# Stick-breaking scores from the 64 rows of each head, in place of zero-padded queries of 128 rows

## The chip, the cores and the metric

The kernel runs as one program on the 8 cores of one Trainium2 chip. The metric is the device time of the slowest core, in microseconds (us). Lower is better. The cores exchange nothing in the part that is changed: each computes the whole first layer for all 1024 tokens by itself and then its own 128 tokens of the second.

## The reference

A hybrid layer (three mixers side by side) is followed by a second layer. The change touches one of the three mixers, stick-breaking attention, with 4 heads of 64 channels over 1024 tokens:

```python
def stickbreak_branch(q, k, v):
    ...
    def block(args):
        qb, n = args
        z = jnp.einsum('bhqd,bhsd->bhqs', qb, kh).astype(jnp.float32) * (S_DH ** -0.5)
        tpos = n * S_BLOCK + jnp.arange(S_BLOCK)
        strict = kpos[None, :] < tpos[:, None]
        log_keep = jnp.where(strict, jax.nn.log_sigmoid(-z), 0.0)
        suffix = lax.cumsum(log_keep, axis=log_keep.ndim - 1, reverse=True) - log_keep
        a = jnp.where(strict, jnp.exp(jax.nn.log_sigmoid(z) + suffix), 0.0)
        return jnp.einsum('bhqs,bhsd->bhqd', a.astype(vh.dtype), vh)
```

Beside it, in the same stage of the kernel, runs the sliding-window attention (`swa_branch`: 6 heads of 64 channels, softmax over the last 128 keys).

## The kernel before

The program is a row of blocks with a barrier of all engines after each. One block, the attention stage, holds both attentions; the mixer before it (mLSTM) and the output projection after it are blocks of their own, so what this stage wins or loses, the kernel does.

The stage works in units. A unit `u` of stick-breaking is one head for one tile of 128 queries: `n = u // 4` is the tile (0 to 7), `h = u % 4` the head, 32 units in all. A unit of tile n has 128(n+1) keys, so units grow from 128 to 1024 keys. A unit `m` of the sliding window is a pair of heads of one tile, 24 units in all. Step `i` of each engine's loop handles stick unit i and window unit i at different ages; after step 26 only stick units are left. Each engine has its own order, written out by hand:

- TensorE (PE), step i: transposes of stick weights i-2 (L889; in two parts from 5 key blocks on, with a copy of part one by ScalarE between them), window scores i (L868), window transposes (L879), window outputs (L903), stick outputs i-3 (L916), and at the end stick scores of unit i+1: the earlier keys in pieces of 512 (L853), the tile's own keys (L857) and the additive mask as identity times mask (L858).
- ScalarE (ACT), step i: |z| of unit i (L957, waits for the scores), the copy of transposed weights (L976), exp and log (L962, L964), window exps (L947), weights (L969).
- VectorE (DVE), step i: window results (L1001, L1006), window bias and maxima (L1021, L1024), copies (L1033), and for stick unit i: L1041, the running sum L1043 and L1046, which frees the scores' PSUM banks.
- GpSimd (POOL), for each tile: the padded queries of L821, and then, two tiles behind, four operations on the mLSTM result (L828 to L835).
- SyncE issues three loads at the start of the stage: the alibi table and two halves of the sinks, for which VectorE's first instruction (L1050) waits.

Two heads of 64 channels share a column of 128 partitions in `sq` (queries) and `sk` (keys). Before, GpSimd writes for each head a tile of 128 rows in which the other head's half is multiplied by 0 (`half`), and TensorE contracts over all 128 rows. The scores have two pairs of PSUM banks, taken in turn: unit u waits for L1046 of unit u-2.

Of the kernel before, what the change touches and what calls it, by code (L numbers as in the profile page):

```python
# [13 lines left out]
ALU = mybir.AluOpType  # L14
# [6 lines left out]
P = 128  # L21
D = 1024
KT = D // P
T = 1024
# [5 lines left out]
AH, AKV, AD, AW = 6, 2, 64, 384  # L30
SH_, SD, SW = 4, 64, 256
OFF = dict(mu=0, mv=384, mi=768, mf=772, mz=776, aq=1160, ak=1544, av=1672, az=1800,
           sq=2184, sk=2440, sv=2696, sz=2952)
# [53 lines left out]
def build(nc, a, out):  # L87
# [4 lines left out]
    def at(name, offset, *shape, parts=P, dtype=F32):  # L92

        return nc.alloc_sbuf_tensor_at(name, [parts, *shape], dtype, offset=SBUF_BASE + 4 * offset)
# [37 lines left out]
    with ctx:  # L132
        ctx.enter_context(nc.allow_non_contiguous_dma(reason="a few per-channel columns"))
        ps = ctx.enter_context(nc.psum_tensor("ps", [P, 8, 512], F32))
# [23 lines left out]
        half = col[:, 498:500]  # L158
# [181 lines left out]
        aq = at("aq_T", 42544, 3, T)  # L340
        ak = at("ak_T", 45616, 2, T)
        sq = at("sq_T", 48688, 2, T)
        sk = at("sk_T", 50736, 2, T)
# [236 lines left out]
        for s in range(TT):  # L580
            t0 = P * s
            while t0 < T:
                w = min(512, T - t0)
# [183 lines left out]
        sb_T = at("stick_T", 6656, 2, TT, P)  # L767
        pT = at("swa_probs_T", 8704, 2, 4, P)

        sq_pad = [at(f"stick_q_padded{h}", 12800 + T * h, T) for h in range(SH_)]  # L770
        aq_pad = [at(f"swa_q_padded{h}", f, T) for h, f in enumerate((16896, 17920, 18944, 19968, 20992, 25088))]

        PAIRS = AH // 2
# [8 lines left out]
        st_z, st_ln, st_vec, st_log, st_exp, st_tr, st_copied, st_pv, st_out, e_act = (  # L782
            sem(f"st_{n}") for n in ("z", "ln", "vec", "log", "exp", "tr", "copied", "pv", "out", "act"))
        padded, pool_vec = sem("padded"), sem("pool_vec")
        PADS = SH_ + AH
        NM, NU = TT * PAIRS, TT * SH_
        with nc.Block() as block:
            def scores(u):
# [25 lines left out]
            @block.gpsimd  # L814
            def _(pool):
                def pad_queries(n):
                    rows = slice(P * n, P * (n + 1))
                    for pads, q in ((sq_pad, sq), (aq_pad, aq)):
                        for h, pad in enumerate(pads):
                            e = h % 2  # L820
                            nc.gpsimd.tensor_scalar(pad[:, rows], q[:, h // 2, rows], half[:, e:e + 1], None,  # L821
                                                    ALU.mult).then_inc(padded, 1)

                def cell_result(n):

                    ht = h_m[:, n]
                    rows_of = ht.rearrange("p h e -> p (h e)")
                    nc.gpsimd.tensor_tensor(ht, ht, ms_m[:, MH * n:MH * (n + 1)].unsqueeze(2).to_broadcast([P, MH, MD]),  # L828
                                            ALU.mult).then_inc(pool_vec, 1)
                    pool.wait_ge(pool_vec, 3 * n + 1)  # L830
                    nc.gpsimd.tensor_tensor(rows_of, rows_of, hn_g[:, :], ALU.mult).then_inc(pool_vec, 1)
                    pool.wait_ge(pool_vec, 3 * n + 2)
                    nc.gpsimd.tensor_tensor(rows_of, rows_of, cuT[:, n, :], ALU.add).then_inc(pool_vec, 1)
                    pool.wait_ge(pool_vec, 3 * n + 3)
                    nc.gpsimd.tensor_tensor(g_all[:, n, 0:MW], g_all[:, n, 0:MW], rows_of, ALU.mult)  # L835

                for n in range(TT + 2):
                    if n < TT:
                        pad_queries(n)
                    if n >= 2:  # L840
                        cell_result(n - 2)

            @block.tensor
            def _(pe):
                def stick_scores(u):
                    n, h = u // SH_, u % SH_
                    pe.wait_ge(padded, PADS * n + SH_)
                    if u >= 2:
                        pe.wait_ge(st_log, u - 1)
                    q = sq_pad[h][:, P * n:P * (n + 1)]  # L850
                    for c in range(0, P * n, 512):
                        w = min(512, P * n - c)
                        nc.tensor.matmul(ps[:, 2 * (u % 2) + c // 512, 0:w], q, sk[:, h // 2, c:c + w], start=True, stop=True)  # L853


                    own_keys = ps[:, 2 * (u % 2) + n // 4, P * (n % 4):P * (n % 4 + 1)]
                    nc.tensor.matmul(own_keys, q, sk[:, h // 2, P * n:P * (n + 1)], start=True, stop=False)  # L857
                    nc.tensor.matmul(own_keys, ident, nstrict, start=False, stop=True).then_inc(st_z, 1)  # L858

                def swa_scores(m):  # L860
                    n, j = m // PAIRS, m % PAIRS
                    pe.wait_ge(padded, PADS * (n + 1))
                    if m:
                        pe.wait_ge(swa_bias, m)
                    lo = P * (n - 1) if n else 0
                    for e in range(2):
                        h = 2 * j + e
                        mm = nc.tensor.matmul(ps[:, 4, 256 * e + P * key_blocks(n)[0]:256 * (e + 1)],  # L868
                                              aq_pad[h][:, P * n:P * (n + 1)],
                                              ak[:, 0 if h // 3 == e else 1, lo:P * (n + 1)], start=True, stop=True)  # L870
                    mm.then_inc(swa_qk, 1)

                def swa_transposes(m):
                    pe.wait_ge(swa_exp, m + 1)
                    if m:
                        pe.wait_ge(swa_pT, m)
                    for e in range(2):
                        for b in key_blocks(m // PAIRS):
                            tr = nc.tensor.transpose(ps[:, 5, 256 * e + P * b:256 * e + P * (b + 1)],  # L879
                                                     probs[:, m % 2, e, P * b:P * (b + 1)], ident)  # L880
                    tr.then_inc(swa_tr, 1)

                def stick_transposes(u, g):
                    s0, s1 = parts(u)[g]
                    pe.wait_ge(st_exp, u + 1)
                    if u or g:
                        pe.wait_ge(st_copied, parts_before(u) + g)
                    for s in range(s0, s1):
                        tr = nc.tensor.transpose(ps[:, 6, P * (s - s0):P * (s - s0 + 1)],  # L889
                                                 sb_b[:, u % 3, P * s:P * (s + 1)], ident)  # L890
                    tr.then_inc(st_tr, 1)

                def swa_outputs(m):
                    n, j = m // PAIRS, m % PAIRS
                    pe.wait_ge(swa_pT, m + 1)
                    if m:
                        pe.wait_ge(swa_out, m)
                    if m >= SH_:
                        pe.wait_ge(st_out, m // SH_)
                    for e in range(2):  # L900
                        kv = (2 * j + e) // 3
                        for b in key_blocks(n):
                            mm = nc.tensor.matmul(swa_out_ps[:, AD * e:AD * (e + 1)], pT[:, m % 2, 2 * e + b, :],  # L903
                                                  avsv[:, n - 1 + b, AD * kv:AD * (kv + 1)],
                                                  start=(b == key_blocks(n)[0]), stop=(b == 1))
                    mm.then_inc(swa_pv, 1)

                def stick_outputs(u):
                    n, h = u // SH_, u % SH_
                    pe.wait_ge(st_copied, parts_before(u + 1))  # L910
                    if u:
                        pe.wait_ge(swa_out, min(u, NM))
                    if h == 0 and n:
                        pe.wait_ge(st_out, n)
                    for s in range(n + 1):
                        mm = nc.tensor.matmul(ps[:, 7, SD * h:SD * (h + 1)], sb_T[:, u % 2, s, :],  # L916
                                              avsv[:, s, P + SD * h:P + SD * (h + 1)], start=(s == 0), stop=(s == n))
                    mm.then_inc(st_pv, 1)

                stick_scores(0)  # L920
                for i in range(NU + 3):
                    if 2 <= i < NU + 2:
                        stick_transposes(i - 2, 0)
                    if i < NM:
                        swa_scores(i)
                    if 2 <= i < NU + 2 and len(parts(i - 2)) > 1:
                        stick_transposes(i - 2, 1)
                    if 2 <= i < NM + 2:
                        swa_transposes(i - 2)
                    if 3 <= i < NM + 3:  # L930
                        swa_outputs(i - 3)
                    if i >= 3:
                        stick_outputs(i - 3)
                    if i + 1 < NU:
                        stick_scores(i + 1)
# [1273 lines left out]
```

## Time and profile before

| | |
|---|---|
| median of 3 runs | 1355.74 us (1350.14 to 1367.04) |
| profiled execution, span of its slowest core (0) | 1342.3 us |
| spans of its 8 cores | 1324.5 to 1342.3 us |
| TensorE busy / VectorE / ScalarE / GpSimd | 88% / 49% / 30% / 16% of the span |
| the attention stage | 519.5 to 707.9 us of the span |

The profile reports the span from the first instruction to the last; the profiled execution's own time is not reported beside it. The lowest of the three runs lies 7.8 us above the span and the median 13.4 us: this is what lies around the span, together with the spread between executions.

### The profile page before, as it was taken

What the parts mean: (1) busy time and instruction counts of PE and PEld (TensorE: products, weight loads), DVE (VectorE), ACT (ScalarE), POOL (GpSimd) and SP (SyncE); (2) the same over time, 40 slices, a digit from 0 to 9 for tenths busy, and PEclk for the clock granted to TensorE, in tenths of its full rate; (3) what the DMA queues carried; (4) which work ended last, traced back from release to release, by engine and by line L of the source; (5) the groups of instructions that cost most, each with busy time, mean ns of one, the idle gap of its engine ahead of it and who ended that gap; (6) DMA issues with size and microseconds to landing.
All of it is one profiled execution on the core that took longest, in us unless ns stands there. A gap on an engine that the chain in (4) does not pass through costs nothing. (4 is left out here: it accounts for less than half of the span.)

```text
span 1342.3 us, 17565 instructions; the slowest of 8 cores (1324.5 to 1342.3 us)
## 1 busy us (share of the span) xinstructions
PE 1175.7 (88%) x7119; PEld 982.3 (73%) x7119; DVE 661.5 (49%) x1199; ACT 407.9 (30%) x713; POOL 210.1 (16%) x327
## 2 busy tenths in 40 slices
PE   4689999999988985889788996889996798979987
PEld 0368799789964655777666785749886786879987
DVE  0242122244324454999856444459999826124431
ACT  0443132432244253667762222130000034201101
POOL 0010000000000005990005000000688400000000
PEclk9889999999987897999986997899997898889999
DMA  9525122222310001000008001904203570066754
GB/s 269 171 79 188 63 95 88 86 94 95 99 27 0 1 1 24 1 1 1 1 1 256 28 0 59 322 0 156 96 1 128 187 251 0 1 250 223 287 195 159
DMA packets 26640, 133.79 MB, mean 100 GB/s; under 512 B 4768, under 2 KB 5296, under 8 KB 21696
## 3 DMA queue, kind: packets, MB, share of 16 engines
q1 hardware_dynamic: 24544, 128.34, 27.8%
q10 hardware_dynamic: 1760, 4.31, 1.0%
q8 instruction: 57, 0.93, 0.3%
q0 software_dynamic: 256, 0.01, 0.1%
q14 instruction: 23, 0.19, 0.1%
HBM read 131.61 MB, written 0.52 MB: 98 GB/s over the span
## 5 line engine op out<-in xcount | busy, mean ns | idle before, releaser
L513 DVE TENSOR_TENSOR w_in_low<-w_in_ring,w_in_high 128x1024 fp32r<-128x1024 f32 (+2 forms) x52 | 61.0, 1187 | 196.7 <-ACT w_in_high L433 196.4
L404 PE MATMUL ps<-w_in_high,h_split 128*128 128x256 f32 x672 | 144.2, 283 | 0.0
L404 PEld LDWEIGHTS ps<-w_in_high,h_split 128*128 128x128 f32 x672 | 113.0, 192 | 0.0
L1426 PE MATMUL ps<-own_h_T,weight_ring 128*128 128x130 f32 (+1 forms) x704 | 92.3, 295 | 10.9 <-DVEq L1994 10.9
L1426 PEld LDWEIGHTS ps<-own_h_T,weight_ring 128*128 128x128 f32 x704 | 91.3, 202 | 12.1 <-DVEq L1994 11.3
L821 POOL TENSOR_SCALAR stick_q_padded<-sq_T,col 128x128 f32<-128x128 f32 x32 | 20.3, 650 | 440.6 <-POOLq L587 440.6
L1426 PE MATMUL ps<-h_T,weight_ring 128*128 128x130 f32 x704 | 81.3, 279 | 3.7 <-DVE h_T L2086 3.7
L1426 PEld LDWEIGHTS ps<-h_T,weight_ring 128*128 128x128 f32 x704 | 81.1, 195 | 4.0 <-DVE h_T L2086 4.0
L409 PE MATMUL ps<-h_split,w_in_high 128*128 128x512 f32 (+2 forms) x288 | 82.1, 393 | 1.6 <-DVE h_split L506 1.6
L433 ACT CAST w_in_high<-w_in_ring 128x1024 fp32r<-128x1024 f32 (+2 forms) x52 | 52.7, 1019 | 69.9 <-DMA w_in_ring<-in_w_in 69.0
L409 PEld LDWEIGHTS ps<-h_split,w_in_high 128*128 128x128 f32 (+2 forms) x288 | 52.0, 181 | 16.1 <-issue 1.8
L404 PE MATMUL ps<-w_in_high,h_high_first 128*128 128x256 f32 x224 | 63.8, 285 | 0.0
L404 PE MATMUL ps<-w_in_low,h_high_first 128*128 128x256 f32 x224 | 63.4, 283 | 0.0
L404 PE MATMUL ps<-w_in_low,h_split 128*128 128x256 f32 x224 | 63.4, 283 | 0.0
L1659 POOL TENSOR_TENSOR conv_T<-conv_T,conv_term 128x130 f32<-128x130 f32 x90 | 49.5, 550 | 7.5
L1043 DVE TENSOR_TENSOR_SCAN stick_a<-masks,stick_b 128x128 f32<-128x128 f32 (+7 forms) x32 | 46.5, 1452 | 1.1
L311 PE MATMUL ps<-w_mod_shift_scale,c_on_four_rows 128*4 128x512 f32 x64 | 30.0, 625 | 19.2 <-DMA w_mod_shift_scale<-in_w_mod 18.4
L667 PE MATMUL ps<-q_T,k_T 96*128 96x512 f32 (+3 forms) x96 | 43.0, 585 | 3.2 <-DVE decay_scores L733 3.0
L1628 PE MATMUL ps<-feed_forward_T,weight_ring 128*128 128x128 f32 x352 | 41.2, 282 | 5.0 <-DVE feed_forward_T L2091 5.0
L1628 PEld LDWEIGHTS ps<-feed_forward_T,weight_ring 128*128 128x128 f32 x352 | 41.0, 198 | 5.1 <-DVE feed_forward_T L2091 5.1
L1656 POOL TENSOR_SCALAR conv_term<-gated_u,channel_columns 128x130 f32<-128x130 f32 x90 | 43.1, 479 | 8.8
L404 PEld LDWEIGHTS ps<-w_in_low,h_high_first 128*128 128x128 f32 x224 | 43.0, 192 | 0.2 <-issue 0.2
(372 smaller groups left out, 2495.0 us busy)
## 6 DMA issues: line engine op xcount, KB each, us to landing
weight_ring<-in_win SPq DMA_DIRECT2D x12, 2048.0 KB, 9.9
w_in_ring<-in_w_in SPq DMA_DIRECT2D x44, 512.0 KB, 4.5
weight_ring<-in_up SPq DMA_DIRECT2D x11, 2048.0 KB, 8.3
weight_ring<-in_down SPq DMA_DIRECT2D x8, 1408.0 KB, 6.9
w_mod_shift_scale<-in_w_mod SPq DMA_DIRECT2D x4, 2048.0 KB, 26.4
x_tok<-in_x SPq DMA_DIRECT2D x8, 512.0 KB, 18.0
w_mod_gate<-in_w_mod SPq DMA_DIRECT2D x4, 1024.0 KB, 7.2
w_out<-in_w_out SPq DMA_DIRECT2D x2, 2048.0 KB, 14.0
```

What stands on the lines that cost most here:

```text
L311: mm = nc.tensor.matmul(ps[0:ROWS, 0, :], c_rows[:, k, :], w_mod[:, j, k, :], start=(k == 0), stop=(k == KT - 1))
L404: mm = nc.tensor.matmul(ps[:, b + i // 2, WIDE * (i % 2):WIDE * (i % 2 + 1)], h[:, k, P * i:P * (i + 1)], w, start=start, stop=stop)
L409: mm = nc.tensor.matmul(ps[0:width, b + g, :], w[:, first:first + width], h[:, k, :], start=start, stop=stop)
L433: nc.scalar.copy(w_tile(w_parts_in[0], v, k0, k1), w_tile(w_ring, v, k0, k1)).then_inc(wi_high, 1)
L513: nc.vector.tensor_tensor(w_tile(w_parts_in[1], v, k0, k1), w_tile(w_ring, v, k0, k1), w_tile(w_parts_in[0], v, k0, k1).bitcast(F32), ALU. ...
L667: nc.tensor.matmul(ps[:, 2 + g % 3, 0:w], k_m[:, h, P * s:P * (s + 1)], q_m[:, h, t0:t0 + w], start=True, stop=True).then_inc(s_full, 1)
L821: nc.gpsimd.tensor_scalar(pad[:, rows], q[:, h // 2, rows], half[:, e:e + 1], None, ALU.mult).then_inc(padded, 1)
L1043: nc.vector.tensor_tensor_scan(e[:, ::-1], ones[:, 0:1].to_broadcast([P, w]), b[:, ::-1], 0.0, ALU.mult, ALU.add).then_inc(st_vec, 1)
L1426: mm = nc.tensor.matmul(ps[:, b + j // 2, width * (j % 2):width * (j % 2 + 1)], w[:, k, P * j:P * (j + 1)], x[:, k, first:first + width], ...
L1628: mm = nc.tensor.matmul(ps[:, b, 0:P], w[:, k, :], actT[:, k, :], start=(k == 0), stop=(k == FT - 1))
L1656: nc.gpsimd.tensor_scalar(pool_term[:, :], x_t, w_t, 0.0, ALU.mult, ALU.add).then_inc(pool_step, 1)
L1659: ins = nc.gpsimd.tensor_tensor(y, y, pool_term[:, :], ALU.add)
```

## The change

The padded copies of the stick-breaking queries are gone, and with them 4 of the 10 GpSimd operations of each tile (32 of 80 in all), their share of the semaphore `padded`, and TensorE's wait for it ahead of the stick scores. The score matmuls now take the 64 rows of the head from `sq` and `sk` where they lie: partitions 0 to 63 for even heads, 64 to 127 for odd ones. The columns that stream, the number of matmuls and the order on TensorE stay; the mask matmul (L858 of before) still has 128 rows and adds to the same PSUM region. The window's queries are padded as before.

```diff
-        PADS = SH_ + AH
+        PADS = AH
...
-                    for pads, q in ((sq_pad, sq), (aq_pad, aq)):
-                        for h, pad in enumerate(pads):
-                            e = h % 2
-                            nc.gpsimd.tensor_scalar(pad[:, rows], q[:, h // 2, rows], half[:, e:e + 1], None,
-                                                    ALU.mult).then_inc(padded, 1)
+                    for h, pad in enumerate(aq_pad):
+                        e = h % 2
+                        nc.gpsimd.tensor_scalar(pad[:, rows], aq[:, h // 2, rows], half[:, e:e + 1], None,
+                                                ALU.mult).then_inc(padded, 1)
...
                 def stick_scores(u):
                     n, h = u // SH_, u % SH_
-                    pe.wait_ge(padded, PADS * n + SH_)
                     if u >= 2:
                         pe.wait_ge(st_log, u - 1)
-                    q = sq_pad[h][:, P * n:P * (n + 1)]
+                    rows = slice(SD * (h % 2), SD * (h % 2 + 1))
+                    q, k = sq[rows, h // 2, P * n:P * (n + 1)], sk[rows, h // 2, :]
                     for c in range(0, P * n, 512):
                         w = min(512, P * n - c)
-                        nc.tensor.matmul(ps[:, 2 * (u % 2) + c // 512, 0:w], q, sk[:, h // 2, c:c + w], start=True, stop=True)
+                        nc.tensor.matmul(ps[:, 2 * (u % 2) + c // 512, 0:w], q, k[:, c:c + w], start=True, stop=True)
...
-                    nc.tensor.matmul(own_keys, q, sk[:, h // 2, P * n:P * (n + 1)], start=True, stop=False)
+                    nc.tensor.matmul(own_keys, q, k[:, P * n:P * (n + 1)], start=True, stop=False)
                     nc.tensor.matmul(own_keys, ident, nstrict, start=False, stop=True).then_inc(st_z, 1)
```

## Rows read from the trace of the kernel before

**Rows 1.** Busy time by stretch, core 0 (us and count by engine, granted clock)
```profile
519.00:530.00 11.00, 3.30 (x12) 2.71 (x12) 0.42 (x3) 3.26 (x7) 10.40 (x18) 0.50 0.35 73
540.00:640.00 100.00, 88.29 (x606) 74.98 (x606) 97.36 (x179) 71.34 (x175) 64.50 (x80) 1.00 0.01 1
640.00:696.00 56.00, 44.36 (x296) 36.61 (x297) 45.28 (x46) 42.52 (x62) 0.00 (x0) 0.96 0.00 1
```

**Rows 2.** Timeline, core 0, the stage's start (start us, us, engine, line)
```profile
519.60 2.35 POOL L821 TENSOR_SCALAR stick_q_padded<-sq_T,col 128x128 f32<-128x128 f32 x4 [440.56 <-POOLq L587]
...
529.72 0.16 DVE L1050 COPY swa_scores<-col 128x6 f32<-128x6 f32 x1 [10.54 <-DMA col<-in_a_sinks]
...
534.32 0.42 DVE L1021 SCALAR_TENSOR_TENSOR swa_scores<-ps,alibi 128x256 f32<-128x256 f32 x1 [0.67 <-PE ps L868]
```

**Rows 3.** Timeline, core 0, the middle of the stage, window and stick together
```profile
627.31 0.94 ACT L964 ACTIVATE stick_a<-stick_a,col 128x768 f32<-128x768 f32 x1
...
629.00 0.95 DVE L1041 SCALAR_TENSOR_TENSOR stick_b<-ps,stick_a 128x768 f32<-128x768 f32 x1
```

**Rows 4.** Timeline, core 0, one unit of the last tile, and its period
```profile
675.14 1.02 ACT L957 ACTIVATE stick_a<-ps 128x1024 f32<-128x1024 f32 x1 [0.86 <-PE ps L858]
...
676.79 0.52 PE L889 MATMUL ps<-masks,stick_b 128*128 128x128 f32 x3 [1.25 <-ACT stick_T L976]
...
677.14 1.67 PE L916 MATMUL ps<-av_sv,stick_T 128*128 128x64 f32 x14
...
678.65 1.72 PE L853 MATMUL ps<-sk_T,stick_q_padded 128*128 128x512 f32 x4
...
680.86 1.02 ACT L957 ACTIVATE stick_a<-ps 128x1024 f32<-128x1024 f32 x1 [0.76 <-PE ps L858]
```

**Rows 5.** VectorE's waits in the whole stage, core 0
```profile
DVE stick_b L1041 <- ACT stick_a L964: 7.8, 8, 2.4
```

**Rows 6.** VectorE's running sum (L1043), core 0: a stretch of 16, then single ones
```profile
530.00:600.00 70.00, 15.51 (x16) 0.96 0.01 1
...
578.13 1.23 DVE L1043 TENSOR_TENSOR_SCAN stick_a<-masks,stick_b 128x512 f32<-128x512 f32 x1
594.25 1.97 DVE L1043 TENSOR_TENSOR_SCAN stick_a<-masks,stick_b 128x512 f32<-128x512 f32 x1
600.21 2.17 DVE L1043 TENSOR_TENSOR_SCAN stick_a<-masks,stick_b 128x640 f32<-128x640 f32 x1
606.50 1.49 DVE L1043 TENSOR_TENSOR_SCAN stick_a<-masks,stick_b 128x640 f32<-128x640 f32 x1
```

**Rows 7.** TensorE around a matmul of 16 rows, second layer, core 0
```profile
1123.10 0.49 PE L1589 MATMUL ps<-masks,probs 128*128 128x128 f32 x3
1123.52 0.48 PE L1604 MATMUL ps<-probs_T,values 16*128 16x128 f32 x2
1123.94 0.38 PE L1607 MATMUL ps<-probs_T,values 128*128 128x128 f32 x1
```

**Rows 8.** Matmuls of 4 rows at 440.74, and the granted clock around them, core 0
```profile
440.74 1.98 PE L661 MATMUL ps<-M_rows,head_rows 4*128 4x512 f32 x4
...
440.00:443.00 3.00, 3.00 (x13) 1.66 (x12) 1.92 (x6) 0.00 (x0) 0.00 (x0) 0.96 0.00 0
443.00:446.00 3.00, 3.00 (x4) 1.09 (x4) 2.20 (x2) 0.73 (x2) 0.00 (x0) 0.50 0.00 0
```

**Rows 9.** Core 4: a stretch at half clock among stick units
```profile
662.78 0.92 ACT L957 ACTIVATE stick_a<-ps 128x896 f32<-128x896 f32 x1 [1.63 <-PE ps L858]
...
667.81 3.30 PE L853 MATMUL ps<-sk_T,stick_q_padded 128*128 128x512 f32 x4
...
672.00 1.02 ACT L957 ACTIVATE stick_a<-ps 128x1024 f32<-128x1024 f32 x1 [4.69 <-PE ps L858]
...
667.00:671.00 4.00, 4.00 (x10) 2.36 (x10) 3.34 (x3) 0.31 (x1) 0.00 (x0) 0.50 0.00 0
675.00:683.00 8.00, 6.76 (x42) 5.06 (x41) 6.32 (x5) 6.79 (x9) 0.00 (x0) 1.00 0.01 2
```

More of the change, by code:

```diff
@@ L768, in build @@
         pT = at("swa_probs_T", 8704, 2, 4, P)
-        sq_pad = [at(f"stick_q_padded{h}", 12800 + T * h, T) for h in range(SH_)]
         aq_pad = [at(f"swa_q_padded{h}", f, T) for h, f in enumerate((16896, 17920, 18944, 19968, 20992, 25088))]
```

## The prediction

> **What bounds the kernel now.** The page's overview shows TensorE busy for 88% of the span, but a change in one stage is worth what that stage's own limit makes of it, so I read the attention stage by itself, first by stretches, then by waits, then by timeline.
>
> The stage has three parts. At its start nothing runs at speed: the clock is at 0.50 of full, which is its lower level, 1.2 GHz, and TensorE is busy for 3.3 of 11 us [rows 1]. In the middle, 540 to 640 us, VectorE is busy for 97.36 of 100 us and bounds the work, with TensorE at 88.29. In the last part, 640 to 696 us, neither is full: VectorE 45.28 of 56 us, TensorE 44.36. There the waits name the limit: VectorE waits for ScalarE's logarithm in 8 units, 7.8 us in all [rows 5], and the timeline shows why. ScalarE starts on a unit's scores (L957, 675.14) and then copies transposed weights (L976). TensorE waits 1.25 us for that copy, transposes the second part (L889, 676.79), does the outputs (L916) and the next scores (L853, then own keys and mask), and ScalarE starts again at 680.86 [rows 4]. That is a ring TensorE, ScalarE, TensorE of 5.72 us, of which about 4.1 us are TensorE's. Whatever TensorE spends more in the last eight units lengthens the stage one for one; in the middle it doesn't at first, since the logarithm of a unit is ready at 628.25 and VectorE takes it at 629.00 [rows 3].
>
> **The change, part by part.**
>
> *The padding and its wait.* At the start TensorE waits for the first four padded tiles, which keep GpSimd from 519.60 for 2.35 us, and six more follow for the window. The scores and the window's tiles now come those 2.35 us earlier. It is worth nothing: VectorE's first instruction waits for the sinks' transfer until 529.72 [rows 2], and that is issued by SyncE and untouched. If this transfer were early, the wait removed would be worth its 2.35 us. Later GpSimd is tiles ahead of TensorE and nobody waits for it.
>
> *GpSimd's load on VectorE.* The running sum over 512 keys takes 1.23 us or 1.97 us, over 640 keys 2.17 or 1.49 us [rows 6]; the long ones lie where GpSimd is at work, which it is until about 606 us. Sixteen sums, four of each size, take 15.51 us [rows 6]; at 1.23 us for 512 keys and some 0.27 us less for each 128 keys fewer they would take 4 x (1.23 + 0.96 + 0.69 + 0.42) = 13.2, so the surplus is 2.3 us, and 0.68 us with the seventeenth: 3.0 us. The change takes 32 paddings of 0.59 us, as four take 2.35 us [rows 2], 19 us of GpSimd's time, so GpSimd is done before the sums of 594 and 600 us and their surplus of 0.74 and 0.68 us goes; what stays lies on smaller sums. VectorE is the bound there: a gain of 1.4 us, between 0 and 3.0.
>
> The Trainium skill (SBUF — State Buffer, Who interferes with whom) states that a VectorE instruction with two SBUF inputs contends with a GpSimd instruction that reads SBUF. The trace agrees: the sum has two such inputs and is lengthened by up to 0.74 us.
>
> *The matmuls themselves.* Columns and passes stay. No matmul of 64 rows is in this trace. The nearest rows are the four of 4 rows and 512 columns: 1.98 us for four [rows 8], against 1.72 us for four of 128 rows [rows 4], with the clock falling inside the former. So no gain and no loss from the row count: 0.
>
> *Going in and out of 64 rows.* Around a matmul of 16 rows the starts are 1123.32 (the last of three that are 0.11 us apart from 1123.10), 1123.52, and 1123.94 for the next of 128 rows [rows 7]. At the usual 0.11 us apiece the last would start at 1123.65, so one visit costs 0.29 us. Each of the 32 units now makes one visit: out of the 128-row outputs into the scores, and out again for the mask. Zero would be the lower end (two halves might overlap), twice 0.29 the upper, as every visit has two changes; I take 0.29, the only row there is. In the middle it is covered by VectorE's 97%, with 0.75 us to spare at unit 21 [rows 3]; without that cover it would cost 0.29 per unit. In the last 8 units it counts in full: 8 x 0.29 = 2.3 us. At the start VectorE waits 0.67 us for L868 behind the scores of unit 2 [rows 2], so three units count there too: 1.0 us, up to 1.7 at half clock.
>
> The Trainium skill (TensorEngine Tiling (Array Packing), Key Properties) states that changing the tiling mode drains TensorE, which speaks against this change; rows 7 agree that something of that kind is paid. Without that cost the sum below would be 3.3 us less.
>
> *The clock.* This is the term that decides. TensorE is busy without a gap from 440 to 443 us, at 0.96 of full clock, and in that stretch stand four matmuls of 4 rows. Still without a gap the clock is at 0.50, its lower level, in 443 to 446 us [rows 8]. Being busy is thus not enough: matmuls in few rows don't hold the clock up as those in 128 rows do. Now the stick scores drop from 128 rows to 64, and they are the largest dense piece of TensorE's work in the last part (1.72 of 5.72 us, own keys on top). That part is thin already. On core 4 the clock was at 0.50 in 667 to 671 us and back at 1.00 after 675 us [rows 9]. With half the rows in the scores, I expect the clock to fall in the last part on most cores, and to stay down, since at half clock the ring is filled mostly with scores of 64 rows and outputs of 64 columns.
>
> The price of a unit at half clock: four score matmuls take 3.30 us instead of 1.51 (they are of 896 keys) [rows 9], so 1.8 us more; outputs at 1.67 us double nearly, 1.5 more; own keys and mask, the 0.49 us between 680.37 and 680.86, 0.5 more; the second transposes of 0.52 us [rows 4] 0.4 more. Together 4.2 us. The period on core 4, 672.00 - 662.78 = 9.22 us against 5.72, confirms the size, as its stretch covered most of one unit. If the clock falls at about 670 us, three units follow at that price: 13 us. The bounds are 0 (it doesn't fall more than now) and 8 x 4.2 = 34 us.
>
> *Sum* against the profiled execution: 1342.3 + 2.3 + 1.0 - 1.4 + 13 = about 1357 us span. The median of the runs shown is 1355.74, so I put it at 1355.7 + 15 = **1371 us**, 1.1% slower. That is less than the 2% (27 us) which a measurement of this kernel can tell from no change.
>
> **The rivals.**
>
> *The clock doesn't mind.* If the array's activity is judged by something in which 64 rows are enough, only the small terms are left: 2.3 + 1.0 - 1.4 = +1.9 us, 1357.6 us. For it: 64 rows are far from 4, and no row here shows what lies between. Against it: the last part falls now and then even with 128 rows [rows 9].
>
> *The clock is lost early and for long.* If the lower activity already falls short where the window's units end, at stick unit 24, all eight units go at half clock, 34 us, and some stretches of the middle with them: TensorE's 88.29 us per 100 would not fit at half clock, so each us of such a stretch costs up to 0.77 us. That gives 1355.7 + 34 + 2 = 1392 us, slower by more than 2%. It decides from seven units on (7 x 4.2 = 29 us). For it: the slowest of 8 cores counts, and one unlucky core suffices. Against: the middle has windows' matmuls of 128 rows and up to 512 columns among the scores.
>
> *The change pays.* If going in and out of 64 rows is hidden and the clock holds, the 3.0 us of lengthened sums are the most to win: 1353 us. For it speak the rows of the sums; against it that VectorE doesn't bound the last part.
>
> *A dearer visit.* At twice 0.29 us the last part and the start pay 3.3 us more, and in the middle 0.58 of the 0.75 us to spare are gone. That gives 1374 us with the clock's term and 1361 us without it, and lies inside the range.
>
> **How the numbers follow.** The clock falls in the last part and stays down for some two to six units: 0.50, 1364 to 1382. It doesn't fall more than now: 0.27, 1357 with 3 to either side for the visits. Lost early: 0.17, 1383 to 1395. The change pays: 0.06, 1353. For 8 in 10 I leave out most of the early loss and the lower edge of the gain: 1353 to 1386. Chances: faster by over 2% 0.01; within 2% 0.81; slower by over 2% 0.18, which is the early loss and the rim of the first case. About the likeliest case alone the range would be 1364 to 1382.
>
> **What would show it.** GpSimd should end near 582 us and no sum be lengthened after that. The first VectorE instruction of the stage should still wait for the sinks until about 10 us into it. Between the last output matmul and the first score matmul, and ahead of the mask, a gap should show that is not there now, 0.29 us in sum. The granted clock should be at 0.50 on most cores somewhere between 645 and 690 us and the period of units 28 to 31 go from 5.7 to about 10 us. The prediction is wrong if the clock stays at 1.00 there, or if the fall comes back within one unit as on core 4 now, since then each fall costs 3 us and not 13.

## The result, and the profile of the changed kernel

The changed kernel takes 1374.48 us (median of 4 runs, 1366.39 to 1390.15) against 1355.28 us, a ratio of 1.0133 with an interval of 1.0084 to 1.0183. The forecast was 1371 us, so 1.1%. Some executions of every version take longer, with the cores of a die at a lower granted clock; the ratios leave them out, the medians in us do not, and the trace of experiment e10 below is of such an execution, though in this stage the means of its two dies agree (174.5 and 173.4 us).

First the cores. Columns: span from the first to the last instruction, mean granted clock. Before, the spans were 1324.5 to 1342.3 us.

```profile
core 0: 1358.2 us, clock 0.909
...
core 5: 1364.6 us, clock 0.904
core 6: 1352.7 us, clock 0.922
core 7: 1348.6 us, clock 0.917
```

All cores are longer, by 13.6 to 32.0 us, so this isn't one unlucky core. Next the stage on core 5, the slowest, by stretches (its sinks arrive at 536.77, so the stretches are those of [rows 1] moved by 7, the last cut where the clock changes). Each row has the stretch, its length, the busy us and number of instructions of TensorE, its weight loads, VectorE, ScalarE and GpSimd, then the granted clock, DMA share and GB/s.

```profile
526.00:537.00 11.00, 4.15 (x12) 2.92 (x12) 0.25 (x3) 3.26 (x7) 10.53 (x19) 0.50 0.32 73
547.00:647.00 100.00, 94.61 (x585) 78.77 (x586) 94.96 (x177) 68.42 (x170) 41.56 (x50) 0.95 0.00 1
647.00:678.00 31.00, 26.66 (x178) 21.78 (x177) 26.05 (x35) 22.46 (x41) 0.00 (x0) 1.00 0.00 1
680.00:703.00 23.00, 21.34 (x70) 15.98 (x70) 11.87 (x8) 11.13 (x15) 0.00 (x0) 0.50 0.00 0
703.00:738.00 35.00, 31.61 (x125) 26.58 (x124) 11.79 (x10) 13.37 (x17) 0.00 (x0) 0.50 0.00 1
```

Against [rows 1]: GpSimd goes from 64.50 to 41.56 us in the middle, as the change says. VectorE is still the busiest there, at 94.96 of 100 us, but TensorE has come up to 94.61, at a mean clock of 0.95. The news is in the last two rows. From about 679 us to the stage's end at 738 us the clock is at 0.50, its lower level of 1.2 GHz. TensorE is busy for 52.95 of 58 us there, a higher share than the 44.36 of 56 us before, since the same work lasts longer at the lower clock; VectorE is busy for 23.66 of the 58 us.

The start of the stage, core 5 (timeline), answers to [rows 2]:

```profile
530.03 1.22 PE L866 MATMUL ps<-ak_T,swa_q_padded 128*128 128x128 f32 x4 [2.17 <-POOL swa_q_padded L819]
...
536.77 0.17 DVE L1048 COPY swa_scores<-col 128x6 f32<-128x6 f32 x1 [10.72 <-DMA col<-in_a_sinks]
...
537.54 1.19 PE L866 MATMUL ps<-ak_T,swa_q_padded 128*128 128x128 f32 x4 [4.85 <-DVE swa_scores L1019]
```

VectorE waits for the sinks as before (10.72 us, before 10.54). TensorE's wait for padding didn't end, it only passed to the window's padding (2.17 us).

One unit of the last tile, first where the clock held (core 6), then where it did not (core 5). Both answer to [rows 4].

```profile
685.79 1.02 ACT L955 ACTIVATE stick_a<-ps 128x1024 f32<-128x1024 f32 x1 [1.19 <-PE ps L856]
...
687.43 0.52 PE L887 MATMUL ps<-masks,stick_b 128*128 128x128 f32 x3 [1.24 <-ACT stick_T L974]
687.79 1.67 PE L914 MATMUL ps<-av_sv,stick_T 128*128 128x64 f32 x14
...
689.39 1.77 PE L851 MATMUL ps<-sk_T,sq_T 64*128 64x512 f32 x4
...
691.00 0.38 PE L855 MATMUL ps<-sk_T,sq_T 64*128 64x128 f32 x2
691.31 0.49 PE L856 MATMUL ps<-masks 128*128 128x128 f32 x2
...
691.83 1.02 ACT L955 ACTIVATE stick_a<-ps 128x1024 f32<-128x1024 f32 x1 [1.08 <-PE ps L856]
```

```profile
696.38 1.02 ACT L955 ACTIVATE stick_a<-ps 128x1024 f32<-128x1024 f32 x1 [5.01 <-PE ps L856]
...
698.02 0.87 PE L887 MATMUL ps<-masks,stick_b 128*128 128x128 f32 x3 [0.83 <-ACT stick_T L974]
...
698.69 3.08 PE L914 MATMUL ps<-av_sv,stick_T 128*128 128x64 f32 x14
...
701.70 3.35 PE L851 MATMUL ps<-sk_T,sq_T 64*128 64x512 f32 x4
...
706.24 1.02 ACT L955 ACTIVATE stick_a<-ps 128x1024 f32<-128x1024 f32 x1 [4.91 <-PE ps L856]
```

The period is 6.04 us in the first and 9.86 us in the second, where it was 5.72 us. In the first, the matmuls themselves take what they took. What is new is the time between them: the four score matmuls and what follows them up to ScalarE's start take 691.83 - 689.39 = 2.44 us, before 680.86 - 678.65 = 2.21 us, and the scores start 0.09 us later after the outputs (1.60 us after their first, before 1.51). In all 0.32 us per unit. In the second unit outputs and scores take nearly twice as long.

VectorE's waits over the whole stage (us, times, longest), core 5, against [rows 5]:

```profile
DVE stick_b L1039 <- ACT stick_a L962: 24.3, 8, 5.7
DVE gates L1011 <- PE ps L914: 13.0, 1, 13.0
```

The eight waits for ScalarE's logarithm have gone from 7.8 to 24.3 us. The second line is the last result's wait for its outputs.

### The profile page after: what moved, and what is told of

It is laid out like the page before. It is cut to its first block and busy times, and to the rows that moved or that the text cites. A ratio compares the mean times of both kernels' runs of the same rounds, so it can differ in the third digit from the quotient of the medians.

```text
span 1364.6 us, 17503 instructions; the slowest of 8 cores (1348.6 to 1364.6 us)
## 1 busy us (share of the span) xinstructions
PE 1219.0 (89%) x7119; PEld 1010.5 (74%) x7119; DVE 664.7 (49%) x1199; ACT 408.3 (30%) x713; POOL 187.0 (14%) x295
## 5 line engine op out<-in xcount | busy, mean ns | idle before, releaser
L819 POOL TENSOR_SCALAR swa_q_padded<-aq_T,col 128x128 f32<-128x128 f32 x48 | 29.4, 627 | 451.9 <-POOLq L587 451.9
L667 PE MATMUL ps<-q_T,k_T 96*128 96x512 f32 (+3 forms) x96 | 51.4, 677 | 2.1 <-DVE decay_scores L733 1.9
L914 PE MATMUL ps<-av_sv,stick_T 128*128 128x64 f32 x288 | 48.8, 332 | 0.2 <-DVE gates L1011 0.2
L914 PEld LDWEIGHTS ps<-av_sv,stick_T 128*128 128x128 f32 x288 | 46.8, 249 | 0.4 <-issue 0.4
L687 PE MATMUL ps<-v_aug,decay_scores 128*128 128x97 f32 x288 | 41.9, 319 | 3.3 <-DVE decay_scores L733 3.3
```

The lines of the kernel that those rows point to most:

```text
L667: nc.tensor.matmul(ps[:, 2 + g % 3, 0:w], k_m[:, h, P * s:P * (s + 1)], q_m[:, h, t0:t0 + w], start=True, stop=True).then_inc(s_full, 1)
```

## The experiments

The times below stand beside this table. It is worked out from the starts of VectorE's running sums in the traces, each counted from the sinks' copy, and is the mean of the 8 cores of the profiled execution.

| kernel | sum of unit 8 | unit 24 | unit 31 | stage, to its last result | ratio, interval |
|---|---|---|---|---|---|
| before | 30.3 | 119.9 | 163.5 | 177.9 | 1 |
| changed | 32.2 | 122.2 | 177.7 | 194.6 | 1.0133, 1.0084 to 1.0183 |
| e1 64 rows, padding kept | 31.1 | 121.7 | 182.0 | 199.0 | 1.0179, 1.0105 to 1.0253 |
| e2 no padding, 128 rows | 31.1 | 120.0 | 164.5 | 180.4 | 1.0008, 0.9982 to 1.0033 |
| e3 visits alone | 31.3 | 122.1 | 170.8 | 187.3 | 1.0063, 1.0037 to 1.0089 |
| e4 changed, last part filled | 32.6 | 122.4 | 168.0 | 179.9 | 0.9996, 0.9969 to 1.0023 |
| e5 64 rows in units 24 to 31 | 29.9 | 120.1 | 179.1 | 196.1 | 1.0194, 1.0104 to 1.0284 |
| e6 64 rows in units 0 to 23 | 31.5 | 122.8 | 167.8 | 183.1 | 1.008, 1.0025 to 1.0135 |
| e7 before, last part filled | 30.2 | 119.8 | 162.8 | 174.4 | 0.9964, 0.993 to 0.9998 |
| e9 before, products held | 29.3 | 116.6 | 163.2 | 177.2 | 0.999, 0.9957 to 1.0023 |
| e10 e7 and e9 together | 29.4 | 116.7 | 162.6 | 173.9 | 0.995, 0.9919 to 0.9981 |
| e11 e4, start filled | 34.1 | 124.4 | 169.4 | 181.0 | 1.0, 0.996 to 1.004 |
| e12 e10, start filled | 33.6 | 120.8 | 167.9 | 179.2 | 0.9999, 0.9965 to 1.0033 |

e1 to e4 were timed beside one set of runs of the kernel before (median 1351.92 us), e5 to e8 beside another (1352.53 us), e9 to e12 beside a third (1351.8 us).

### The two halves of the change: e1 and e2

e1 is the kernel before with the new operands in the matmuls, the padding and its wait still there:

```diff
-                    q = sq_pad[h][:, P * n:P * (n + 1)]
+                    rows = slice(SD * (h % 2), SD * (h % 2 + 1))
+                    q, k = sq[rows, h // 2, P * n:P * (n + 1)], sk[rows, h // 2, :]
```

> One part of the change alone: the score matmuls take the 64 rows of the head, but GpSimd still writes the padded queries and TensorE still waits for them, though nobody reads them. Theory (the rows lower the clock): as slow as the changed kernel, 1.3% above the kernel before, some 1372 us; the granted clock falls to 0.50 among the last eight units and stays there, with 9.9 us a unit, and 6.05 us a unit where it holds. Rival (the slower time comes from taking the padding and its wait away, which moves the start): within 3 us of the kernel before, 1355 us, and 5.71 us a unit at full clock.

e2 is the changed kernel, and differs from it in one line. It leaves out the separation of the two heads: its scores are the sum over both.

```diff
-                    rows = slice(SD * (h % 2), SD * (h % 2 + 1))
+                    rows = slice(0, P)
```

> The other part alone: no padding of the stick queries and no wait for it, but the matmuls keep 128 rows, on unpadded queries. This leaves out the separation of the two heads of a pair (each score is the sum over both), so the output is not the reference's; the instructions are otherwise those of the kernel before. Theory (rows lower the clock): 1354 us, between 1352 and 1357, the last eight units at 5.71 us with the clock at 1.00 there on most cores; the running sums are lengthened as much as now or less, 2 to 4 us in all. Rival (removing the padding makes it slow): 1372 us.

Measured: 1376.41 us for e1 and 1356.39 us for e2. The rows alone make the whole loss, and taking GpSimd's padding away makes no difference that can be told from 1. e2 also tells what counts as a row: before, 64 of the 128 rows of the padded queries hold zeros, in e2 all hold numbers, and both keep the clock: their falls among the last eight units come back within 7 us. Windows of e1's core 4, which lost the clock earliest:

```profile
640.00:660.00 20.00, 18.10 (x72) 15.31 (x73) 12.23 (x19) 9.71 (x16) 0.00 (x0) 0.55 0.00 1
660.00:680.00 20.00, 18.47 (x65) 14.59 (x65) 8.28 (x10) 9.09 (x12) 0.00 (x0) 0.50 0.00 0
680.00:700.00 20.00, 18.34 (x59) 13.48 (x59) 9.00 (x7) 9.75 (x12) 0.00 (x0) 0.50 0.00 1
700.00:720.00 20.00, 18.34 (x65) 14.01 (x63) 9.86 (x8) 10.07 (x12) 0.00 (x0) 0.50 0.00 0
```

TensorE is busy for 73.25 of 80 us and the clock doesn't come back. The Trainium skill (TensorE: Matmul & The Clock Gate, Part 1) has the clock follow how busy the engine is. Taken as busy time alone, the runs disagree. A fair comparison stays at one level, as the same work fills more time at the lower clock. Here are two stretches at 0.50, one of e3 (core 5, scores of 128 rows) and one of e1 (core 4, scores of 64):

```profile
669.50:683.10 13.60, 12.77 (x39) 9.12 (x39) 9.48 (x6) 6.29 (x9) 0.00 (x0) 0.50 0.00 0
655.60:669.20 13.60, 12.83 (x51) 10.89 (x50) 7.36 (x8) 4.97 (x7) 0.00 (x0) 0.50 0.01 1
```

TensorE is as busy in both. After the first the clock rose to 1.00, after the second it stayed down to the stage's end.

### Where the rows matter: e5 and e6

The condition `u >= 24` (e5) or `u < 24` (e6) chooses between the operands of the change and those of before; the padding stays.

> 64 rows in the scores of the last eight units (24 to 31) alone; units 0 to 23 take the padded queries with 128 rows, and GpSimd pads everything as before. Theory (the loss is the clock's fall in the last part, where no other dense work of 128 rows is left): most of the change's loss, 1.0% to 1.6% above the kernel before, 9.9 us a unit after the fall; units 0 to 23 take the same time as before. Rival (the loss is spread over all units by the price of going in and out of 64 rows): a quarter of the loss, 0.3%.

> The complement: 64 rows in units 0 to 23, 128 rows on padded queries in units 24 to 31; GpSimd pads everything. Theory: units 24 to 31 as in the kernel before (5.71 us each at full clock), the first eight units 1 to 3 us longer from the low clock at the start, the middle unchanged: 0.1% to 0.4% above the kernel before. Rival (spread over all units): 0.9% or more.

Measured: 1378.08 us for e5 and 1364.38 us for e6. The last eight units alone give the whole loss, 1.9%. e6 cost more than expected, 0.8% (0.25% to 1.35%). By the table 2.9 us are there at unit 24, 1.4 more come before unit 31, although from unit 24 on it runs the very code of before, and the stage is 5.2 us longer in all; the rest of the 0.8% was not traced. In its units 27 to 30 the clock fell on five cores for 3 to 7 us at a time and came back; in the profile of before it did so in these units on two. But e2, without any matmul of 64 rows, has such falls of 3 us on five cores too, at a ratio of 1.0008. So one traced execution doesn't tell whether e6's middle causes them, and that stays open.

### The price of a visit: e3

To the kernel before, one matmul of 64 rows and 16 columns is added ahead of each unit's scores, into a place that the scores then overwrite:

```diff
                     q = sq_pad[h][:, P * n:P * (n + 1)]
+                    nc.tensor.matmul(ps[:, 2 * (u % 2), 0:16], ident[0:64, :], ident[0:64, 0:16], start=True, stop=True)
```

> The kernel before, all scores with 128 rows and padded queries, and per unit one added matmul of 64 rows and 16 columns ahead of the scores, whose result the scores overwrite: a visit to 64 rows without any work moved there. Theory (rows lower the clock, a visit costs only itself): about 0.35 us more a unit in the last eight (6.1 us) and some 2 us at the start, clock as before; 1359 us, 1357 to 1362. Rival (going in and out of 64 rows opens gaps in which the clock falls): the clock at 0.50 among the last eight units and 1370 us or more.

Measured: 1361.6 us. A unit of the last tile takes 6.18 us in place of 5.71, so 0.47 us with the added matmul. And the clock fell too. Windows of core 5:

```profile
640.00:660.00 20.00, 16.82 (x117) 14.32 (x117) 14.72 (x19) 13.95 (x23) 0.00 (x0) 1.00 0.00 1
660.00:680.00 20.00, 16.69 (x80) 13.18 (x81) 12.36 (x13) 13.86 (x18) 0.00 (x0) 0.74 0.00 1
680.00:700.00 20.00, 16.34 (x81) 13.00 (x82) 12.72 (x9) 11.79 (x15) 0.00 (x0) 0.76 0.00 1
```

With 128-row scores the clock fell at 669 us, came back at 683 and fell again at 693; on the other cores too each fall ahead of the last outputs came back within 3 to 14 us. With 64-row scores it fell and stayed down (e1). That the visits start these falls is not shown, since e2 has falls of 3 us without them. What e3 and e1 show together is that the rows of the scores decide whether a fall lasts.

### Giving the clock back: e4 and e7

Both kernels get one added matmul of 128 rows and 512 columns per step from step 26 on, ahead of the second transposes, where TensorE waits for ScalarE's copy anyway, and one at the end of steps 31 and 32, where no scores are left. It writes to a bank that nobody reads any more. e4 adds it to the changed kernel, e7 to the kernel before.

```diff
                     if 2 <= i < NU + 2 and len(parts(i - 2)) > 1:
+                        if i >= 26:
+                            fill(4)
                         stick_transposes(i - 2, 1)
...
+                def fill(bank):
+                    nc.tensor.matmul(ps[:, bank, :], ident, masks[:, 0:4, :].rearrange("p m k -> p (m k)"), start=True, stop=True)
```

> The changed kernel, and from step 26 on one added matmul of 128 rows and 512 columns per step (identity times masks, into a bank nobody reads any more), placed where TensorE waits 1.2 us for ScalarE's copy, and one each at the end of steps 31 and 32. Theory (work in 128 rows is what is missing for the clock): the clock stays at 1.00 through the last eight units on most cores, 6.05 us a unit, the stage's end after the last scores takes 16 us and not 22; 1358 us, 1354 to 1363. Rival (something else keeps TensorE slow, and added work only adds): 1374 us or more, with the clock at 0.50 as in the changed kernel.

> The kernel before with the same added matmuls from step 26 on as in the filled version of the changed kernel; scores of 128 rows. Theory: 5.71 us a unit in the last eight, no fall there, and the stage's end after the last scores 16 us instead of 21 to 22: 3 to 5 us below the kernel before, 0.3%. Rival (the end of the stage isn't held by the clock): no difference, the end stays at 21 us with the clock at 1.00, or the added work costs 0.85 us a step.

Measured: 1352.07 us for e4 and 1343.81 us for e7. The last part of e4, core 0:

```profile
640.00:660.00 20.00, 17.45 (x116) 14.04 (x116) 15.84 (x22) 14.54 (x27) 0.00 (x0) 1.00 0.00 1
660.00:680.00 20.00, 18.73 (x107) 13.34 (x107) 14.35 (x14) 14.97 (x21) 0.00 (x0) 1.00 0.00 0
680.00:700.00 20.00, 18.71 (x106) 12.71 (x105) 14.22 (x10) 13.84 (x18) 0.00 (x0) 1.00 0.00 1
700.00:720.00 20.00, 13.87 (x90) 10.68 (x88) 14.37 (x23) 6.67 (x8) 7.15 (x4) 0.88 0.72 276
```

The scores still have 64 rows, TensorE has more to do, and the stage is 14.7 us shorter. This settles that the clock is the cause, not the row count as such. No run put a matmul of 64 rows into that wait, so whether the fill needs its 128 rows stays open. From sum 24 to sum 31 seven cores of e4 take 45.0 us (on core 4 the clock fell at 657 us and came back at 671, and it takes 50.6), and those of e7 take 43.0: the 2.0 us are the visits. e7 is faster than both kernels, though its interval nearly reaches 1.

### The running sums: e9

The forecast had a gain of 1.4 us from less contention, and e2 showed none. The traces tell why. In the kernel before, core 0, this is the window's padding of a tile, its fourth operation by itself, and then two of the products of a tile (L828 to L835, each with two inputs in SBUF; one of the four is a sum, called a product here for short):

```profile
576.52 4.39 POOL L821 TENSOR_SCALAR swa_q_padded<-aq_T,col 128x128 f32<-128x128 f32 x6
...
578.26 1.50 POOL L821 TENSOR_SCALAR swa_q_padded<-aq_T,col 128x128 f32<-128x128 f32 x1
...
594.14 0.99 POOL L833 TENSOR_TENSOR h_m<-h_m,skip_rows 128x384 f32<-128x384 f32 x1
595.21 1.80 POOL L835 TENSOR_TENSOR gates<-gates,h_m 128x384 f32<-128x384 f32 x1
```

The sum at 578.13 [rows 6] lies wholly beside the padding and takes 1.23 us. The one at 594.25 lies beside the products and takes 1.97 us. Which instruction suffers depends on which runs first. At 594.25 the product of 594.14 was running and had 0.88 us left: the sum is 0.74 us too long. L835 started during the sum, took 1.80 us in place of 0.99, and ended 0.79 us after it, as if it had waited for the sum's end. The padding of 578.26 did the same: it took 1.50 us in place of 0.59. Wherever a product was running with more than 0.3 us left as a sum began (44 times in the kernel before, 54 in the changed one), the sum's surplus, but for one case, is what the product had left less 0.14 us. Over the 8 cores, 71 sums lie beside padding alone and are 1.7 us too long together (0.02 each); 64 touch a product and are 24.2 us too long (0.38 each). A padding has at most 0.59 us left, and beside padding alone no sum is more than 0.22 us too long. The changed kernel, core 5, does the same (the sum at 584.51 has 384 keys, and takes 0.96 us undisturbed):

```profile
574.30 0.96 DVE L1041 TENSOR_TENSOR_SCAN stick_a<-masks,stick_b 128x384 f32<-128x384 f32 x1
...
584.51 1.69 DVE L1041 TENSOR_TENSOR_SCAN stick_a<-masks,stick_b 128x384 f32<-128x384 f32 x1
```

```profile
574.30 2.52 POOL L819 TENSOR_SCALAR swa_q_padded<-aq_T,col 128x128 f32<-128x128 f32 x3
...
584.39 0.99 POOL L833 TENSOR_TENSOR gates<-gates,h_m 128x384 f32<-128x384 f32 x1
585.35 1.47 POOL L826 TENSOR_TENSOR h_m<-h_m,col 128x384 f32<-128x384 f32 x1
```

The change takes padding away and keeps all 32 products, which only fall on earlier sums: 64 sums now begin beside a running product, before 58. To test it, e9 leaves the padding and holds the products of the kernel before until the middle is over:

```diff
-                for n in range(TT + 2):
-                    if n < TT:
-                        pad_queries(n)
-                    if n >= 2:
-                        cell_result(n - 2)
+                for n in range(TT):
+                    pad_queries(n)
+                pool.wait_ge(st_log, 24)
+                for n in range(TT):
+                    cell_result(n)
```

> The kernel before, 128 rows and padding kept; only GpSimd's order is changed: all padding first, and the 32 products and sums of the first part's result (instructions with two SBUF inputs) held until the logarithm of stick unit 23 is done. Theory A: running sums are lengthened by GpSimd's two-input instructions and hardly by the padding (before: 24.2 us of 26.0 us of surplus on 8 cores in sums that lie beside the former). Then the surplus per core falls from 3.2 us to under 0.6 us, the stage is 2.5 to 3 us shorter, ratio 0.997 to 1.0; the last part, in which VectorE has room, is not longer. Theory B: any GpSimd work lengthens the sums. Then the padding, now packed tighter, keeps a surplus of 2 us or more.

Measured: 1349.36 us, no difference that counts. But inside the stage the mechanism shows. In the first 24 sums the surplus falls from 3.23 to 0.43 us per core, and the sum of unit 24 starts 3.3 us earlier. In the last eight it rises from 0.02 to 2.52 us. The gain is lost there, for one part because the clock now fell in units 25 to 28 for about 7 us on seven of eight cores (3 us on the eighth). The other part is the surplus itself: in e10 below, three cores without such a fall still take 44.3 us from sum 24 to sum 31, against 43.0 in e7. Core 0:

```profile
649.10 1.00 POOL L835 TENSOR_TENSOR gates<-gates,h_m 128x384 f32<-128x384 f32 x1
649.25 2.73 DVE L1043 TENSOR_TENSOR_SCAN stick_a<-masks,stick_b 128x896 f32<-128x896 f32 x1
650.06 2.54 POOL L828 TENSOR_TENSOR h_m<-h_m,col 128x384 f32<-128x384 f32 x1
```

```profile
655.00:662.00 7.00, 6.66 (x23) 5.05 (x22) 4.32 (x6) 1.75 (x3) 6.77 (x6) 0.52 0.00 0
664.00:690.00 26.00, 20.49 (x132) 15.98 (x131) 21.58 (x18) 20.71 (x27) 23.71 (x18) 1.00 0.00 1
```

My expected surplus of under 0.6 us held for the part that it was reasoned for and not for all 32 sums: I had not counted those of the last part.

The Trainium skill (SBUF — State Buffer, Who interferes with whom) has every GpSimd instruction that reads SBUF contend with a VectorE instruction of two SBUF inputs. The traces agree, for the padding too, which reads SBUF: it is held by a sum (1.50 us in place of 0.59), and holds one back by up to 0.22 us.

### Adding up, and the start: e10, e8, e11, e12

e10 is e7 with e9's order on GpSimd.

> The kernel before with both: products held as in the run before, and one added matmul of 128 rows and 512 columns per step from step 26 on, which held the clock in the kernel before and made it 0.9964 of its time. If the two add up: ratio about 0.994, mean stage 171.5 us against 177.9. If the products held collide with the last part (VectorE or GpSimd's reads slow the ring), the unit period of the last units rises above 5.71 us and the ratio is 0.996 or more.

Measured: 0.995 (0.9919 to 0.9981), the lowest ratio, with a mean stage of 173.9 us and not 171.5. The fill starts at step 26, and the clock still fell at 649 to 671 us on five cores (six falls). Its difference to e7, 0.9964, is within the intervals.

e8 put two added matmuls ahead of the first scores and two behind those of unit 1, on top of e7. Only one of its four times, 1346.34 us, can be compared with the others, so it has no ratio, and nothing follows from it.

> The same, and besides four added matmuls of 128 rows and 512 columns at the stage's start, two ahead of the first scores and two in step 0, while VectorE waits for the sinks' transfer. Theory: the clock is up to 1.00 when the sinks land, the first eight units take 1 to 2 us less than in the version filled at the end alone: 5 to 7 us below the kernel before. Rival (the start is bound by VectorE and ScalarE, not by the clock): equal to the version filled at the end alone.

e11 and e12 asked the same again with ten and six:

```diff
+                for _ in range(10):
+                    fill(5)
                 stick_scores(0)
...
+                    if i == 0:
+                        for _ in range(6):
+                            fill(5)
```

> The changed kernel with the filled last part (0.9996 of the time before) and, besides, ten matmuls of 128 rows and 512 columns ahead of the first scores and six behind the scores of unit 1, where TensorE waits. Theory: the first eight units take 37 to 38 us with 64 rows in place of 32 to 35, because the clock comes back later (9 us after the sinks in place of 5 to 7); if TensorE is kept busy with 128 rows, they take 33 to 35 us, the low clock ends within 3 us after the sinks, and the ratio is 0.997 to 0.998. Rival: the first units are longer by the visits to 64 rows and by GpSimd's products, not the clock; then they stay at 36 us or more.

> The kernel before (128 rows, padding) with products held, filled last part and filled start. If all three add up: mean stage 169 to 171 us against 177.9, ratio 0.991 to 0.994. If the added matmuls at the start delay the first scores, the first eight units take over 34 us and it is no faster than the kernel with two of the three.

Measured: 1352.8 us for e11 (e4: 1352.07) and 1351.42 us for e12 (e10: 1348.02). The interval that I had named looks like a success: the first eight units take 30 to 31 us in e11 in place of 36 to 38, with the clock up from the sinks on. By the table, counted from the sinks, sum 8 is not earlier but 1.5 us later than in e4. The timeline of core 3 shows why:

```profile
519.34 10.38 PE L919 MATMUL ps<-masks 128*128 128x512 f32 x20 [5.01 <-PEq L587]
...
530.63 0.16 DVE L1060 COPY swa_scores<-col 128x6 f32<-128x6 f32 x1 [11.61 <-DMA col<-in_a_sinks]
...
531.67 5.32 PE L919 MATMUL ps<-masks 128*128 128x512 f32 x12
...
537.47 0.42 DVE L1031 SCALAR_TENSOR_TENSOR swa_scores<-ps,alibi 128x256 f32<-128x256 f32 x1 [4.03 <-PE ps L866]
```

The first group ran for 10.38 us, the second stood in front of the window scores of unit 1, and VectorE waited 4.03 us for them. So these two runs show that a fill of this size in this place doesn't pay; what the low clock at the start costs, they don't tell.

## Why the prediction was right, and where it was not

*The clock, the term that decides.* Forecast: it falls on most cores between 645 and 690 us and stays down, 4.2 us a unit for three units, 13 us. In the changed kernel it fell at 659 to 679 us on six cores and at 696 and 702 us on two, and stayed at 0.50 to the stage's end on all. A unit costs 9.87 - 6.05 = 3.8 us more at half clock. On the mean core the stage is 16.7 us longer: 2.3 up to sum 24, 11.9 from there to sum 31, 2.5 behind it. With the 2.0 us of the visits taken off, the clock's share is 9.9 + 2.5 = 12.4 us. The 9.9 us are some 2.6 units at that price, not three at 4.2; the price was a tenth too high, and the tail behind the last sum, 2.5 us, was not in the sum. That 13 us came so near is in part luck, as these two misses go against each other. That 64 rows hold the clock less well than 128 was inferred from one place with 4 rows [rows 8]; for 64 rows e1 and e5 now show it, and e4 shows that the clock is what costs the time.

*The visits.* Forecast 0.29 us from one row, 2.3 us in the last eight units. Measured 0.33 us per unit where it shows in full (6.05 against 5.72 us), and 2.0 us from sum 24 to sum 31, since around unit 27 the period grows by only 0.10 us (6.41 against 6.31). The rival of twice that fell.

*The start.* Forecast +1.0 us, measured +1.9 us at sum 8. e1 and e2 each have 0.8 us of it, so that the half I left out came with the absent padding: the products of L826 to L833 meet the first sums. That reading is argued from the traces, not tested by a run of its own.

*The matmuls themselves.* Forecast 0. At full clock the four of 512 columns take 1.77 us, before 1.72, and no pass is saved.

*GpSimd's load on VectorE: the step that failed.* Forecast -1.4 us, because "the long ones lie where GpSimd is at work", and GpSimd would be done earlier. It was: it ends 52 to 54 us after the sinks instead of 74 to 77. But the surplus per core rose from 3.2 to 3.9 us in the changed kernel and to 4.1 us in e2. What lengthens a sum is the GpSimd instruction that is running when it begins, by nearly all that this one has left: up to 0.84 us beside a product of 1.00 us, at most 0.22 us beside a padding of 0.59 us. All the products stayed. The row at 578.13 in [rows 6] could have told: 1.23 us in the midst of the padding.

*The padding's wait.* Forecast 0, and e2 confirms it: 1.0008.

The sum was +15 us against about +18 us by the ratio (0.0133 of 1355.28; 11 to 25 us by its interval): about 3 us too low, of which 1.4 us are the contention that didn't come and 0.9 us the start.

## What to carry to other kernels

Before you cut the rows of a matmul to save work elsewhere, look at the granted clock around it: a thin stretch that TensorE holds at full clock with 128 rows may lose it with 64, and a matmul of 128 rows put into a wait gives it back. Read contention from the pairs that overlap, and from which of the two was running first, not from the time in which both engines are at work. Judge a filled or moved start by a milestone counted from what it waits for, since an interval between two of its own steps shrinks when the first one is late.

## What the runs showed of the hardware

- The kernel before had the same weakness: e7 only adds work to it (one matmul of 512 columns in each of the last steps) and takes 0.9964 of its time, because the stage's last results then come out at full clock: 11.6 us behind the last sum in place of 14.4.
- A visit to 64 rows is paid at several places. In core 6 of the changed kernel the matmul starts lie 0.21 us apart at the entry and 0.20 and 0.21 us around the mask, where they lay 0.11 to 0.12 us apart before, together 0.33 us with 0.05 us inside the scores.
- Of a running sum and a GpSimd instruction that reads SBUF, the one that starts second is held by the first: in e9, core 0, the product of 649.10 had 0.85 us left when the sum of 649.25 began, and the sum took 2.73 us in place of 2.02; the product of 650.06 began during the sum, took 2.54 us in place of 0.82, and ended 0.62 us after it.
- Rows of zeros count for the clock as rows of numbers do: the padded queries are half zeros and keep it as the unpadded 128 rows of e2 do (falls of 3 to 7 us among the last eight units in both), while with 64 rows it stays at 0.50 from the fall to the stage's end.
